# Attention in blocks of 1024 queries: one schedule for both kinds of heads, all probability sums on GpSimd

### Which function is being tuned?

```python
def one_block(qblk):
    s = jnp.einsum('bqgrd,bkgd->bgrqk', qblk, k).astype(jnp.float32) * scale
    p = jax.nn.softmax(s, axis=-1).astype(v.dtype)
    return jnp.einsum('bgrqk,bkgd->bqgrd', p, v)
```

### Which lines change?

The 64-row heads follow the loop that the 96-row heads had: one unit at a time, values in groups of four key tiles. Their fills use all 128 rows (the high keys twice, against the high and the low parts of the queries), where two 64-row matmuls stood side by side. Fills and their maxima come in halves of 512 for every block but the first. All additions of all blocks are on GpSimd. Fills run three units ahead of the scores, where it was two; block 0 makes up for the later start with a second fill in some units. The sums of the block before are turned in units 1 and 5 behind the values, where it was 4 and 8 (96 rows) or 2 and 4 (64 rows) before them.

```diff
-    DVE_ADDS = list(range(1, NKT))
-    NADD = len(DVE_ADDS)
+    NADD = NKT - 1
+    RUN_ENDS = (1, 5, 9, 13)
...
+        def wait_added(eng, B, t):
+
+            eng.wait_ge(q["acc_done"], B * NADD + max(1, t) + START)
+
+        def wait_summed(eng, B):
+
+            wait_added(eng, B, NKT - 1)
+
+        AHEAD = 3
+
+        def in_halves(B):
+
+            return 1 <= B < NSB
+
+        def filled(B, r):
+
+            return r if B == 0 else NKT + 2 * (B - 1) * NKT + 2 * r
+
+        def fills_at(B, u):
+
+            if B == 0 and u < NKT - AHEAD:
+                first = u + max(0, (u - 2) // 4)
+                made = [(1, first)] + ([(1, first + 1)] if u in RUN_ENDS[1:] else [])
             else:
...
-        AHEAD = 2
-
-        def in_halves(B):
-
-            return 1 <= B < NMLA * PER
...
+                r = u + AHEAD
+                made = [(B + 1, r) if r < NKT else (B + 2, r - NKT)]
+            return [to for to in made if to[0] < NSB]
...
+            def add(B, t):
+
+                if t > 1:
+                    wait_added(pool, B, t - 1)
+                elif B >= 2:
+                    pool.wait_ge(q["den_turned"], 2 * B - 2 + START)
+                pool.wait_ge(q["exp_done"], B * NKT + t + 1 + START)
+                first = Pb[B * NKT % NPB] if t == 1 else acc[B % 2]
+                pool.tensor_tensor(acc[B % 2][:, :], first[:, :], Pb[(B * NKT + t) % NPB][:, :], ALU.add).then_inc(q["acc_done"], 1)
+
             for h in range(2, NH):
                 for B in range((h - 2) * PER, (h - 1) * PER):
-                    for u in DVE_ADDS:
-                        if is_mla(B // PER):
-                            add(pool, B, u)
+                    for t in range(1, NKT):
+                        add(B, t)
                 pool.wait_ge(q["st_done"], (h - 1) * PER * NKT + START)
...
                 load(h)
+            for B in range((NH - 2) * PER, NSB):
+                for t in range(1, NKT):
+                    add(B, t)
...
-                par = h % 2
+                par, rows = h % 2, slice(0, QK if is_mla(h) else P)
...
-                        if is_mla(h):
-                            qt, kt = tile_queries(Q1[par][0:QK, :], b, t), K1[par][0:QK, k0:k0 + 512]
-                        elif c == 0:
-                            qt, kt = tile_queries(Q1[par][0:HD, :], b, t), K1[par][0:HD, k0:k0 + 512]
-                        else:
-                            qt, kt = tile_queries(Q2[par][HD:P, :], b, t), K1[par][HD:P, k0:k0 + 512]
+                        qt, kt = tile_queries(Q1[par][rows, :], b, t), K1[par][rows, k0:k0 + 512]
                         mm = pe.matmul(out[:, c * 512:(c + 1) * 512], qt, kt, start=True, stop=True)
...
-                for u in range(0, NKT, 2):
-                    fill_ahead(B, u)
-                    for v in range(u, min(u + 2, NKT)):
-                        pe.wait_ge(q["exp_done"], B * NKT + v - 1 + START)
-                        scores(B, v)
+                for u in range(NKT):
+                    for to in fills_at(B, u)[:1]:
+                        fill_ahead(to)
+                    if B * NKT + u >= 2:
+                        pe.wait_ge(q["exp_done"], B * NKT + u - 1 + START)
+                    scores(B, u)
...
+                    if B and u == 9:
+                        turn(B - 1)
+                    if B and u == 1:
+                        for v in range(NKT - 5, NKT):
+                            pv(B - 1, v)
+                    elif u in (5, 9, 13):
+                        for v in range(u - 5, u - 1):
+                            pv(B, v)
+                    if B and u == 1:
...
                         turn_sums(B - 1, 0)
-                    if u == 4:
+                    if B and u == 5:
                         turn_sums(B - 1, 1)
...
                 for u in range(NKT):
-                    to = ahead(B, u)
-                    if to:
+                    if B and u in (2, 6):
+                        sum_keys(B - 1, u // 4)
+                        if u == 6:
+                            inverse(B - 1)
+                    for to in fills_at(B, u):
                         reduce(*to)
                         if to[1] == NKT - 1:
-                            maxima(B + 1)
-                    if u - 1 in DVE_ADDS and not is_mla(h):
-                        add(dve, B, u - 1)
+                            maxima(to[0])
...
-                if not is_mla(h):
-                    add(dve, B, NKT - 1)
```

More of the change, by code:

```diff
@@ L1960, in attention_phase @@
         misc = s.ps("misc", [P, 512])
-        names = ("v_loaded0 v_loaded1 zeroed ones ones_set st_done exp_done pv_done acc_done pool_acc_done "
+        names = ("v_loaded0 v_loaded1 zeroed ones ones_set st_done exp_done pv_done acc_done "
                  "p1_done red_done negm_ready mrow_turned mrow_ready0 mrow_ready1 ot_copied den_turned den_summed rden_ready turned o_ready "
@@ L1972, in loads @@
             return head_loads(l, h, part)
-        def wait_added(eng, B, k):
-            if is_mla(B // PER):
-                eng.wait_ge(q["pool_acc_done"], B * NADD + k + START)
-            else:
[L1979 to L1992, removed]
-            else:
-                ins = eng.tensor_tensor(sums[:, :], sums[:, :], prob[:, :], ALU.add)
-            ins.then_inc(q["pool_acc_done" if is_mla(B // PER) else "acc_done"], 1)
-        AHEAD = 2
-        def in_halves(B):
-            return 1 <= B < NMLA * PER
[L2003 to L2019, removed]
+        def wait_added(eng, B, t):
[11 more added lines that the diff above has]
+                made = [(1, first)] + ([(1, first + 1)] if u in RUN_ENDS[1:] else [])
+            else:
+                r = u + AHEAD
+                made = [(B + 1, r) if r < NKT else (B + 2, r - NKT)]
+            return [to for to in made if to[0] < NSB]
         def tile_queries(rows, b, t):
@@ L2189, in fill @@
                 if r == 0:
-                    for i in range(NT_Q):
-                        t = i if in_halves(B) else i // 2 + i % 2 * (NT_Q // 2)
-                        if in_halves(B) and i == NT_Q // 2:
+                    for t in range(NT_Q):
+                        if in_halves(B) and t == NT_Q // 2:
                             mm.then_inc(q["p1_done"], 1)
                             pe.wait_ge(q["red_done"], filled(B, r) + START)
-                        if is_mla(h):
[L2196 to L2200, removed]
+                        qt, kt = tile_queries(Q1[par][rows, :], b, t), K1[par][rows, LAT:KEYS]
                         mm = pe.matmul(out[:, t * P:(t + 1) * P], qt, kt, start=True, stop=True)
@@ L2243, in turn_sums @@
                 else:
-                    wait_added(pe, B, NADD)
+                    wait_summed(pe, B)
                     if B:
@@ L2252, in turn_last_sums @@
             def turn_last_sums():
-                wait_added(pe, NSB - 1, NADD)
+                wait_summed(pe, NSB - 1)
                 for t in range(NT_Q):
@@ L2303, in product, with fill_ahead @@
                 M.product(pe, misc, c, [O.mod[:, c, 512 * j:512 * (j + 1)] for j in range(4)]).then_inc(q["m_used"], 1)
-            def fill_ahead(B, u):
-                to = ahead(B, u)
-                if not to:
-                    return
+            def fill_ahead(to):
                 h, b = divmod(to[0], PER)
@@ L2329, in _ @@
                 fill(0, r)
-            for r in range(AHEAD):
-                fill(1, r)
             pe.wait_ge(K.qk_loaded[0][1], loads(0, 1))
@@ L2339, in _ @@
                     pe.wait_ge(q[f"v_loaded{h % 2}"], 16 * (h // 2 + 1) + START)
-                if is_mla(h):
-                    for u in range(NKT):
-                        fill_ahead(B, u)
[L2343 to L2364, removed]
-                for u in range(0, NKT, 2):
-                    fill_ahead(B, u)
-                    for v in range(u, min(u + 2, NKT)):
-                        pe.wait_ge(q["exp_done"], B * NKT + v - 1 + START)
-                        scores(B, v)
+                for u in range(NKT):
[4 more added lines that the diff above has]
+                    scores(B, u)
                     if last and u == 4:
@@ L2375, in _ @@
                         context_values()
-                    if u == 2:
+                    if modulate and u % 2 == 0:
+                        products(B, u)
+                    for to in fills_at(B, u)[1:]:
+                        fill_ahead(to)
+                    if B and u == 9:
[7 more added lines that the diff above has]
+                    if B and u == 1:
+                        if modulate and B == 1:
+                            pe.wait_ge(q["m_row_ready"], 4 + START)
+                        elif modulate and B == 2:
+                            pe.wait_ge(q["grown_ready"], 4 + START)
                         turn_sums(B - 1, 0)
-                    if u == 4:
+                    if B and u == 5:
                         turn_sums(B - 1, 1)
```

(19 more changed lines are left out.)

### What does the profiler show before the change?

One profiled execution on the slowest core, in us unless ns is written; L12 is line 12 of the kernel. 1 busy time (PEld: TensorE's weight loads), 2 busy tenths in 40 slices (PEclk: granted clock), 3 DMA queues, 4 the chain that ended last, 5 costly groups with the idle time before them and its releaser, 6 DMA issues. The chain is left out here.

```text
span 3747.4 us, 49792 instructions
## 1 busy us (share of the span) xinstructions
PE 3491.5 (93%) x17409; PEld 2495.0 (67%) x17409; DVE 2660.9 (71%) x5078; ACT 1470.5 (39%) x3062; POOL 788.7 (21%) x519
## 2 busy tenths in 40 slices
PE   6999999688999999989969999996889999999899
PEld 4988788565566554548869887885656665544587
DVE  4549978786455489967735499787865554999676
ACT  4631134492344444441146311343924443444311
POOL 0000000003677810001100000000038787000010
PEclk8999999797999999989979999997979999999899
DMA  7535468616312222124455354686141221320243
GB/s 247 201 132 178 159 181 229 156 33 185 117 56 58 47 47 61 33 79 157 167 157 200 134 178 158 181 230 156 32 94 50 69 49 31 72 48 14 99 170 133
DMA packets 337539, 447.50 MB, mean 119 GB/s; under 512 B 129248, under 2 KB 267904, under 8 KB 320672
## 3 DMA queue, kind: packets, MB, share of 16 engines
q1 hardware_dynamic: 318048, 322.28, 27.9%
q0 software_dynamic: 17216, 122.17, 12.1%
q10 hardware_dynamic: 2048, 0.14, 0.0%
HBM read 290.46 MB, written 153.90 MB: 119 GB/s over the span
## 5 line engine op out<-in xcount | busy, mean ns | idle before, releaser
L2457 ACT ACTIVATE attn_Pb<-attn_ST 128x1024 f32<-128x1024 f32 x544 | 548.3, 1026 | 890.6 <-PE attn_ST L2279 500.0
L1994 POOL TENSOR_TENSOR attn_acc<-attn_acc,attn_Pb 128x1024 f32<-128x1024 f32 x240 | 577.8, 2407 | 145.7 <-ACT attn_Pb L2457 132.9
L2293 PE MATMUL attn_OT<-attn_Pb,attn_V 128*64 128x512 f32 x2176 | 513.8, 603 | 0.0
L2483 DVE TENSOR_REDUCE attn_mx<-attn_p 128x1 f32<-128x512 f32 x448 | 287.9, 684 | 310.1 <-PE attn_p L2215 309.3
L2492 DVE TENSOR_REDUCE attn_mx<-attn_p 128x1 f32<-128x1024 f32 x272 | 331.7, 1219 | 100.5 <-PE attn_p L2215 96.1
L1080 DVE SCALAR_TENSOR_TENSOR gate_GY<-gate_win,w_in_fw,gate_GY 128x1096 f32<-128x1096 f32 x240 | 310.7, 1352 | 0.4
L1994 DVE TENSOR_TENSOR attn_acc<-attn_acc,attn_Pb 128x1024 f32<-128x1024 f32 x240 | 291.5, 1215 | 27.3 <-ACT attn_Pb L2457 26.7
L2293 PEld LDWEIGHTS attn_OT<-attn_Pb,attn_V 128*64 128x64 f32 x2176 | 138.1, 136 | 249.4 <-issue 203.7
L619 PE MATMUL chan_b<-w_in_turned,w_in_hi 128*128 128x256 f32 x896 | 257.4, 287 | 17.6 <-DVE chan_hl L835 12.7
L620 PE MATMUL chan_b<-w_in_turned,w_in_lo 128*128 128x256 f32 x896 | 254.5, 284 | 0.0
L621 PE MATMUL chan_b<-chan_hl,w_in_hi 128*128 128x256 f32 x896 | 253.5, 283 | 0.0
(11 more groups left out here) (396 smaller groups left out, 7420.5 us busy)
## 6 DMA issues: line engine op xcount, KB each, us to landing
w_in_turned<-scratch_HT POOLq DMA_DIRECT2D x66, 1024.0 KB, 5.4
scratch_HT<-w_in_turned SPq DMA_DIRECT2D x34, 512.0 KB, 3.1
scratch_HT<-chan_hl SPq DMA_DIRECT2D x34, 512.0 KB, 4.8
scratch_G<-gate_GT SPq DMA_DIRECT2D x34, 512.0 KB, 2.9
out_G<-scratch_G SPq DMA_DIRECT2D x30, 512.0 KB, 4.7
scratch_QM<-head_QST SPq DMA_DIRECT2D x34, 384.0 KB, 3.7
scratch_KM<-head_KST SPq DMA_DIRECT2D x34, 384.0 KB, 4.8
w_in_raw<-in_w_in SPq DMA_DIRECT2D x96, 128.0 KB, 3.1
```

The lines of the kernel that those rows point to most:

```text
L1994: ins = eng.tensor_tensor(sums[:, :], sums[:, :], prob[:, :], ALU.add)
L2293: mm = pe.matmul(OT[o * HD:(o + 1) * HD, :], V[par][:, kt, :], Pb[unit % NPB][:, o * 512:(o + 1) * 512], start=(kt == 0), stop=(kt == NKT ...
L2457: act.activation(Pb[unit % NPB][:, :], ST[unit % 2][:, :], ACT.Exp).then_inc(q["exp_done"], 1)
L2483: ins = dve.tensor_reduce(mx[B % 2][:, t, 2 * w + c:2 * w + c + 1], half, AX.X, ALU.max)
```

### What were the times without the change?

| what | value |
|---|---|
| device time, median of 3 (range) | 3751.77 us (3749.61 to 3754.15) |
| profiled execution | 3749.09 us, span 3747.4 us |
| busy over the span | PE 93%, PEld 67%, DVE 71%, ACT 39%, POOL 21% |
| 1000 to 1300 us (96-row heads of layer 0) | PE 298.16, DVE 156.31, ACT 122.16, POOL 237.22 us, granted clock 1.00 |
| 1340 to 1640 us (64-row heads of layer 0) | PE 298.15, DVE 274.75, ACT 134.39, POOL 6.16 us, granted clock 1.00 |
| VectorE's additions in the last block of layer 1 | the first starts at 3475.7 us, the last at 3509.7 us (1.2 us long) |

### What was expected?

TensorE alone was to bound the 64-row blocks, with stalls behind VectorE's reductions. The sum was 3751.8 + 21 (64-row blocks) + 7 (last blocks) - 5 (96-row blocks) = 3775 us; predicted 3774 us, range 3742 to 3800.

### Did it help?

Run time went up by 0.92%.

| | before | after |
|---|---|---|
| device time, median (range) | 3751.68 us (3749.61 to 3754.15) | 3786.78 us (3783.67 to 3788.09) |
| ratio, 95% interval | | 1.0092 (1.0075 to 1.0110) |
| profiled execution, span | 3749.09 us, 3747.4 us | 3783.67 us, 3781.9 us |

What follows compares the result with a forecast made beforehand.

Steps and rivals of the forecast that it cites:

- Without waits a 64-row block would take 41.7 us: 64-row blocks, TensorE alone as bound: two score matmuls fewer per key tile than 96-row blocks, 13 us gained over fourteen blocks.
- TensorE stalls 0.1 to 0.3 us in every second unit: 64-row blocks: fills wait for reductions of the one score tile, about 0.5 us more at turned keys; 2.4 us a block.
- GpSimd stays just under the pace: 64-row blocks: GpSimd's additions, 16 x 2.41 = 38.5 us a block, stay just under the block's time.
- The last block of a layer ends 3 to 4 us later: Last block, no fills ahead: GpSimd's 38.5 us replace VectorE's 35.2 us; about 7 us in all.
- The 96-row blocks give back some 5 us: 96-row blocks: slack enough for their sums two to three units earlier, which may give back some 5 us.
- The main term: 64-row blocks: 44.1 us each with waits, 1.5 us more than before; 21 us over fourteen blocks.

### Why the prediction came out right, and which term was wrong

The forecast was 3774 us (3742 to 3800), slower; 3786.8 us were measured, 35 us above the kernel before. The main cause is the one forecast: in the 64-row blocks TensorE, which takes its work in order, stands at the second half of a fill until VectorE has reduced the fill before, because there is one tile for the fills. That costs 2.8 us a block. With the reductions cut to half their columns a block fell from 44.2 to 41.4 us; with the same work, and only a pair of score matmuls moved between the two halves of a fill, to 42.0 us and the whole kernel to 1.0025 of the time before (1.0092 with the change as it was).

Point by point:

- *Without waits a 64-row block would take 41.7 us, 0.9 less than the 42.65 before.* Shown: 41.4 us with the short reductions. The changed schedule has room for a faster block, and its waits gave back more than that. How much of the room comes from the additions taken off VectorE, and how much from the new grouping, no run separates.
- *TensorE stalls 0.1 to 0.3 us in every second unit, and 0.5 us more where VectorE sums turned keys; 2.4 us, 44.1 us a block.* The trace shows 0.27 us in every second unit and 0.47 us at the two sums, where the sum replaces a stall rather than adding to one: 2.5 us in a block read through. The block took 44.2 us. The seven 64-row blocks ahead of a layer's last grew by 7.5 and 7.3 us in the two layers; with the values that moved from the first of them to the last block (3.1 us a layer, an estimate from the 45.7 us that the first took before against 42.65 for the others) that is 21 us, as forecast. The Trainium skill, in Perfetto Trace Analysis under Matmuls in Optimizing Tensor Performance, says that independent matmul groups should rotate through different PSUM banks (of the memory that its results go to), so that emptying one overlaps the next group's matmuls. The trace agrees, from the other side: with no more than two halves of one tile to rotate through, the second half of the next fill would come round 1.37 + 0.23 = 1.60 us after the last fill began (3365.69 to 3367.06 us, and half a fill), but the two reductions begin 0.42 us after that and take 1.29, and so TensorE stalls.
- *GpSimd stays just under the pace with 38.5 us a block.* Right for the changed kernel: with its additions in the 64-row blocks halved a block still took 44.2 us. It is a near thing: with the stalls gone TensorE waited 2.45 us for GpSimd's last sum in a block that began with GpSimd issuing a head's loads. The Trainium skill, GPSIMD Engine Reference, 3.1 Elementwise, gives an addition (N=2048) on GpSimd as 1.96 times one on VectorE; the trace agrees at 1024 columns, with 2.41 against 1.215 us, 1.98 times.
- *The last block of a layer ends 3 to 4 us later, 7 us in all, because GpSimd's 38.5 us of additions replace 35.2 on VectorE.* Too small. The additions took 40.5 us there (3506.5 to 3547.0 us in layer 1). From its first exponential to its output the last block took 7.3 us more in each layer; without the 3.1 us of moved values that is 4.3, or 8.6 us in all. With half of the additions left out 22.73 - 20.27 = 2.5 us a layer came back; what the rest is no run separates.
- *The 96-row blocks give back some 5 us.* This is the step that failed. A layer's 96-row blocks but the first gave back 0.6 us in layer 0 and 0.5 in layer 1, all of them together. Most took 49.69 us for 49.6: in a block of layer 1 read through, the score matmuls start every 0.23 us before and after, so there were hardly any waits for an earlier turning of the sums to fill.
- *The start of a layer* had no term in the sum, and cost 5.4 us: from a layer's first fill to the second block's first exponential it took 3.45 us longer in layer 0 and 1.92 in layer 1. Two fills that stood before the first scores, where TensorE has to wait for the first maxima anyway, now run between the scores. In layer 0 TensorE did 2.8 instead of 6.1 us of work in the 13 us before the first scores, and in the 6 us from there it was granted 0.50 of its full clock, its lower level, where it had been granted 0.65. With three fills put back ahead of the scores it was granted 0.78 in those 6 us, and the whole loss came back in both layers (87.7 us after 91.9, with 88.5 before; 80.2 after 82.0, with 80.0 before).

Together: 21 us in the 64-row blocks, 8.6 at the two ends, 5.4 at the two starts, 1.1 less in the other 96-row blocks, and 0.8 outside of all these (1.4 us were lost ahead of layer 0's first fill) are the 34.6 us by which the span grew. The forecast's sum had 21, 7, nothing and 5 less, which is why it came to 3775 and not to 3787. The main term came out as forecast, in part by luck: a 64-row block without waits takes 0.3 us less than forecast, and the waits cost 0.4 more.

Taking the additions off VectorE was not a mistake in this order of work: with the 64-row additions put back on VectorE and all else as changed, a block took 53.5 us and the kernel 1.04 of the time before. In the kernel before, with two key tiles at a time and whole 1.22 us reductions, VectorE carried both at 42.65 us a block; which part of that order let it do so no run separates.

### What carries over to other kernels?

Before work is moved off an engine, follow the loop of the buffer that it shares with the bounding engine: how long after a tile is filled it is empty, against when the next fill comes. Here the next use came 0.1 us too early by the forecast's sum (1.62 us after the fill began, against 1.72 for the reductions), and TensorE, which takes its work in order, stalled 0.27 us in every second unit of a run. Other work of its own put between the halves of a fill (one pair of score matmuls) took most of that away without adding any work: 42.0 us a block instead of 44.2.

An engine's total work in a block only says what it takes at least: with one buffer its work has to fit in each run of units, not in the block's sum (53.5 us a block, where VectorE's work was 44). In a timeline, look from the start of one bar to the start of the next: a wait inside a pair of matmuls made the pair's row longer (0.89 instead of 0.62 us), and the busy share stayed at 99%. And where work is regrouped, look at both ends of the stretch: some of it may only have moved from the first block to the last.

### What did the runs show of the hardware?

Two 64-row matmuls of 512 columns on different halves of the 128 rows, which start together, were followed by the next matmul 0.43 us later in the kernel before (3349.84 to 3350.27 us):

```profile
3349.84 0.50 PE L2215 MATMUL attn_p<-first_K,first_Q 64*128 64x512 f32 x1 [0.31 <-DVE attn_mx L2492]
3349.84 0.49 PE L2215 MATMUL attn_p<-first_K,attn_Q 64*128 64x512 f32 x1
3350.27 0.73 PE L2282 MATMUL attn_ST<-first_Q,first_K 128*128 128x512 f32 x2
```

Two 128-row matmuls of 512 columns, one behind the other, take 0.46 us in the changed one (3365.69 to 3366.15 us). Standing side by side saved 0.03 us of TensorE's time, so giving it up for 128-row fills cost 17 x 0.03 = 0.5 us a block.
